# More homes for streamed weights, and loads issued two at a time, in a hybrid decoder layer

## The edit

The ring has 8 buffers instead of 7. The home in the region of the mixed keys opens when the RWKV preparation has ended (`prepared`), not when the RWKV output is kept (`y_kept`). In place of a home that opened at `y_kept`, one in the region of the attention scores opens when attention has ended. From the third load on, SyncE waits for the landing of the load two places ahead. Tensors that stood in these places move: `y1`, `y2`, `merged_t`, `z`, `x_own`, `h_t` to the region of the temporaries, `rk` and `conv_u` over `lora_up`, `en_1` over `conv_raw`, `ones` over the near keys. Copies into `conv_raw` wait for `prepared`, and the load of `x_own` waits for `y_kept`.

```diff
+AHEAD = 2
-RAWS, BESIDE = 7, 2
+RAWS, BESIDE = 8, 2
...
-        ln_wb, e = at("ln_wb", [P, 2, NH // 2, HD], AT_KMIX)
-        y1, e = at("y1", [P, NH // 2, HD], e)
-        y2, e = at("y2", [P, NH // 2, HD], e)
-        rk, e = at("rk", [P, NJ, OWN], e)
+        rk, e = at("rk", [P, NJ, OWN], AT_OWN)
         conv_u, e = at("conv_u", [P, CJ, OWN], e)
...
         mix_raw, e = raw("mix", AT_KMIX)
+        ln_wb, e = at("ln_wb", [P, 2, NH // 2, HD], e)
...
+        tmp[1]["en"], e = at("en_1", [P, SEQ], AT_CONV)
...
+        ones, _ = at("ones", [P, P], AT_KEYS)
...
-        tmp_raw, e = raw("tmp", e)
+        merged_t, e = at("merged_t", [P, 4, 2, OWN], e)
+        z, e = at("z", [P, HALF], e)
+        x_own, e = at("x_own", [P, HALF], e)
+        h_t, e = at("h_t", [P, 4, 2, OWN], e)
...
+        score_raw, e = raw("score", AT_SCORES)
+        gains, e = at("gains", [P, 2, HALF], e)
...
-        homes += [(t, AFTER_ATT, NEVER) for t in att_raws]
+        homes += [(t, AFTER_ATT, NEVER) for t in att_raws + [score_raw]]
         TILE_HOMES = len(homes)
         homes += [(t, p, NEVER) for t, p in zip(rwkv_raws, AFTER_TILE)]
         RWKV_HOMES = len(homes)
-        homes += [(t, stop, NEVER) for t in (tmp_raw, mix_raw)]
+        homes += [(t, A_END, NEVER) for t in (mix_raw,)]
...
             def load(n):
                 i = raw_of[n]
+                if n >= AHEAD:
+                    sp.wait_ge(raw_loaded[raw_of[n - AHEAD]], raw_turn[n - AHEAD])
                 if raw_prev[n] is not None:
                     sp.wait_ge(products_done, slot_mark(raw_prev[n]))
...
                 elif RWKV_HOMES <= i < GATE_HOME:
-                    sp.wait_ge(y_kept, 1)
+                    sp.wait_ge(prepared, NJ)
...
             pool.wait_ge(products_done, marks[AFTER_ATT])
+            g.dma_start(gains[:], gains_in).then_inc(late_loaded, 16)
+            pool.wait_ge(y_kept, 1)
             g.dma_start(x_own[:], x_own_in).then_inc(late_loaded, 16)
-            g.dma_start(gains[:], gains_in).then_inc(late_loaded, 16)
...
                     view = src[:, 0:4 * TAIL].rearrange("p (a b) -> p a b", a=4)
+                    if t > 0:
+                        act.wait_ge(prepared, NJ)
...
                     if t == CONV_T:
+                        act.wait_ge(prepared, NJ)
                         s.copy(conv_raw[:, 0:CJ, TAIL - OWN:TAIL], view).then_inc(unit_read, 1)
```

More of the change, by code:

```diff
@@ L290, in hybrid_layer @@
         q_far = fixed("q_far", [P, AJ - 2, P])
+        AT_CONV = base[0]
         conv_raw = fixed("conv_raw", [P, 3 * CJ, TAIL])
@@ L309, in hybrid_layer @@
         small = fixed("small", [P, 64])
-        ones = fixed("ones", [P, P])
         AT_RW = base[0]
@@ L325, in hybrid_layer @@
         AT_PK = o
-        ln_wb, e = at("ln_wb", [P, 2, NH // 2, HD], AT_KMIX)
-        y1, e = at("y1", [P, NH // 2, HD], e)
-        y2, e = at("y2", [P, NH // 2, HD], e)
-        rk, e = at("rk", [P, NJ, OWN], e)
+        rk, e = at("rk", [P, NJ, OWN], AT_OWN)
         conv_u, e = at("conv_u", [P, CJ, OWN], e)
-        assert e <= AT_PK
+        assert e <= AT_OWN + size([P, NJ * P])
         e = AT_RW
@@ L366, in hybrid_layer @@
             row = {}
-            for name in ("sig_w", "sig_a", "kk", "norm", "k2", "cum", "prev", "ep", "en"):
+            for name in ("sig_w", "sig_a", "kk", "norm", "k2", "cum", "prev", "ep") + ("en",) * (1 - i):
                 row[name], o = at(f"{name}_{i}", [P, SEQ], o)
             tmp.append(row)
+        tmp[1]["en"], e = at("en_1", [P, SEQ], AT_CONV)
+        assert e <= AT_CONV + size([P, 3 * CJ, TAIL])
         e = AT_TMP
@@ L387, in hybrid_layer @@
         AT_DISTANCE = e
-        distance, e = at("distance", [P, 2, KEYS], e)
+        distance, AT_END = at("distance", [P, 2, KEYS], e)
         f_stat, e = at("f_stat", [P, FT, OWN], AT_TMP)
+        y1, _ = at("y1", [P, NH // 2, HD], AT_TMP)
+        y2, _ = at("y2", [P, NH // 2, HD], AT_TMP + size([P, NH // 2, HD]))
         f_tok, e = at("f_tok", [P, 2, 256], e)
         f_silu, e = at("f_silu", [P, 2, 256], e)
-        tmp_raw, e = raw("tmp", e)
+        merged_t, e = at("merged_t", [P, 4, 2, OWN], e)
+        z, e = at("z", [P, HALF], e)
+        x_own, e = at("x_own", [P, HALF], e)
+        h_t, e = at("h_t", [P, 4, 2, OWN], e)
         assert e <= AT_KEYS
@@ L398, in hybrid_layer @@
         assert e <= AT_SCORES
[L399 to L404, removed]
+        score_raw, e = raw("score", AT_SCORES)
+        gains, e = at("gains", [P, 2, HALF], e)
+        assert e <= AT_END
         ps = ctx.enter_context(nc.psum_tensor("ps", [P, 8, SEQ], F))
```

## What the kernel has to compute

```python
def reference(x, ...):                       # x: (1, 512, 1024) float32, DEPTH = 1
    for l in range(DEPTH):
        h = rmsnorm(x, norm_mix_pre[l])
        p_rwkv, p_conv, p_attn, p_gate = jnp.split(h @ w_in[l], IN_SPLITS, axis=-1)
        y_a = rwkv7_time_mix(p_rwkv, ...)    # token shift, lora decays, delta-rule state over 512 tokens
        y_b = short_conv_mix(p_conv, conv_w[l])
        y_c = dilated_attention_mix(p_attn)  # 3 groups of heads, dilations 1, 4, 16
        g_a, g_b, g_c = jnp.split(jax.nn.sigmoid(p_gate), N_BRANCH, axis=-1)
        merged = g_a * (y_a @ wb[:512]) + g_b * (y_b @ wb[512:1024]) + g_c * (y_c @ wb[1024:])
        x = x + rmsnorm(merged @ w_out[l], norm_mix_post[l])
        h = rmsnorm(x, norm_ffn_pre[l])
        gate, up = jnp.split(h @ w_ffn_in[l], 2, axis=-1)
        x = x + rmsnorm((jax.nn.silu(gate) * up) @ w_ffn_out[l], norm_ffn_post[l])
    return x
```

## Baseline

| what | us |
|---|---|
| median of 3 runs | 391.54 (387.39 to 396.91) |
| the profiled execution's own time | 387.42 |
| its span, slowest core (core 4) | 385.9 |
| spans of the 8 cores | 372.4 to 385.9 |
| PE busy | 330.1 (86%) |
| DVE busy | 144.6 (37%) |
| ACT busy | 117.3 (30%) |

### Profiler output for the unedited kernel

How to read it: one execution, slowest core, us unless ns; L and a number is a source line. 1 busy time by engine, 2 the same in 40 slices (tenths; PEclk the granted TensorE clock), 3 DMA queues, 4 the chain that set the end, 5 groups by cost and what they waited for, 6 DMA issues and landing times.

```text
span 385.9 us, 8848 instructions; the slowest of 8 cores (372.4 to 385.9 us)
## 1 busy us (share of the span) xinstructions
PE 330.1 (86%) x3647; PEld 192.1 (50%) x3647; DVE 144.6 (37%) x334; ACT 117.3 (30%) x245; POOL 3.7 (1%) x11
## 2 busy tenths in 40 slices
PE   0898899998799799879999869998969499997772
PEld 0334343447688688768896655433423233332230
DVE  1517465364366136750366624570430200000001
ACT  2313786876302422205630321104210310000002
POOL 1000000000100000000000001000000000000000
PEclk9999999999788788888888877889988789999998
DMA  7999720124800350366647099999999999999970
GB/s 190 320 328 338 251 110 29 80 109 146 265 3 2 121 211 2 118 217 180 258 162 278 25 309 301 340 337 344 339 346 337 342 329 311 334 335 335 341 317 27
DMA packets 13159, 87.45 MB, mean 227 GB/s; under 512 B 1600, under 2 KB 1856, under 8 KB 3136
## 3 DMA queue, kind: packets, MB, share of 16 engines
q1 hardware_dynamic: 12672, 85.31, 65.3%
q0 software_dynamic: 448, 1.57, 1.3%
HBM read 86.62 MB, written 0.26 MB: 225 GB/s over the span
## 4 chain that ended last, share of the span: by engine, by line
PE 62%; DMA 11%; DVE 9%; SPq 6%; issue 6%; ACT 5%; DVEq 0%; ACTq 0%
PE ps L1297 17%; DMA w_raw<-weights 11%; PE ps L1315 10%; SPq L610 6%; PE ps L1308 5%; PE ps L1513 3%; PE ps L1344 3%; PE ps L1490 2%; PE ps L1353 2%; PE ps L1302 2%; PE ps L1369 2%; PE ps L1480 1%; PE ps L1378 1%; PE ps L1545 1%; PE ps L1320 1%
## 5 line engine op out<-in xcount | busy, mean ns | idle before, releaser
L1297 PE MATMUL ps<-xn,w_raw 128*128 128x512 f32 x112 | 49.3, 595 | 1.8 <-DVE xn L957 1.8
L1297 PEld LDWEIGHTS ps<-xn,w_raw 128*128 128x128 f32 x112 | 21.0, 190 | 29.5 <-issue 29.5
L1308 PE MATMUL ps<-xs_own,w_raw 128*64 128x68 f32 (+1 forms) x640 | 25.4, 241 | 2.5 <-ACT rw L661 1.5
L1088 DVE SCALAR_TENSOR_TENSOR f_tok<-ps,small,f_silu 128x256 f32<-128x256 f32 (+1 forms) x6 | 2.8, 461 | 62.5 <-ACT f_silu L779 62.5
L1297 PE MATMUL ps<-xg,w_raw 128*128 128x512 f32 x32 | 16.0, 653 | 10.9 <-DMA w_raw<-weights 10.9
L1308 PEld LDWEIGHTS ps<-xs_own,w_raw 128*64 128x64 f32 x640 | 23.1, 152 | 3.8 <-issue 3.2
L1165 DVE TENSOR_TENSOR tt<-tt,ps 64x128 f32<-64x128 f32 (+1 forms) x48 | 13.8, 287 | 18.0 <-PE ps L1513 17.5
L1315 PE MATMUL ps<-w_raw,h_t 128*64 128x512 f32 x72 | 16.9, 597 | 3.0 <-DMA w_raw<-weights 3.0
L1297 PEld LDWEIGHTS ps<-xg,w_raw 128*128 128x128 f32 x32 | 6.6, 211 | 19.1 <-issue 19.1
L1127 DVE TENSOR_TENSOR mt<-ps,consts 128x256 f32<-128x256 f32 x16 | 6.2, 420 | 24.1 <-PE ps L1490 13.8
L1185 DVE TENSOR_TENSOR state<-state,ps 128x256 f32<-128x256 f32 x7 | 2.9, 421 | 32.2 <-PE ps L1545 32.2
(11 more groups left out here) (264 smaller groups left out, 534.2 us busy)
## 6 DMA issues: line engine op xcount, KB each, us to landing
w_raw<-weights SPq DMA_DIRECT2D x43, 1024.0 KB, 15.4
w_raw_rwkv<-weights SPq DMA_DIRECT2D x12, 1024.0 KB, 16.1
w_raw_xn<-weights SPq DMA_DIRECT2D x6, 1024.0 KB, 13.9
w_raw_att<-weights SPq DMA_DIRECT2D x6, 1024.0 KB, 20.1
x_win<-x_window SPq DMA_DIRECT2D x4, 512.0 KB, 11.3
w_raw_beside<-weights SPq DMA_DIRECT2D x2, 1024.0 KB, 29.9
w_raw_tmp<-weights SPq DMA_DIRECT2D x2, 1024.0 KB, 27.7
w_raw_mix<-weights SPq DMA_DIRECT2D x2, 1024.0 KB, 29.0
```

The source lines that it names most:

```text
L1297: ins = t_.matmul(ps[:, bank(u), 0:many], w[:, c:c + P], given, start=(k == 0), stop=(k == KT - 1))
L1308: ins = t_.matmul(ps[r, bank(u), a * width:(a + 1) * width], w[:, c + r.start:c + r.stop], given, start=(p == first_of_unit[u]), stop=True ...
```

## A guess before measuring

The prediction took the core's DMA queue from 222 us on as the bound. It summed 391.5 - 6.2 - 0.8 + 1 = 385.5 us, less another microsecond for other transfers: 384.5 us, range 377 to 392.

## On the chip

The edit cost 3.8% of the run time.

The kernel after took 402.84 us (median of 5 runs, 398.91 to 403.5), beside 387.55 us for the kernel before in the same comparison (386.42 to 396.91, 5 runs). The ratio is 1.0378, 95% interval 1.0272 to 1.0484: slower, where faster was forecast.

What follows compares the result with a forecast made beforehand.

Steps and rivals of the forecast that it cites:

- The bound: From 222 us to the end: the core's DMA queue sets the time, some 49 loads at about 335 GB/s until 374 us.
- PE has slack after 316 us: Closing products after 316 us: PE is paced by the weight loads, so it does not set the end.
- The homes: Weight loads ahead of 222 us: the eighth buffer and mix home hold two more loads, 2 x 3.1 = 6.2 us less.
- The 50.2 us of SyncE's waits on one product line: SyncE waiting for old products to free homes, cited as showing the queue had room before 222 us, share 0.44 from 200.
- the third home: Score home, open after attention: opens when the queue is already full, changes little, at most 1.6 us less.
- The hold: SyncE's wait for the load two ahead: two in flight carry over 400 GB/s, enough for 335; 0 to 3 us off the gain.
- The other side: Strongest way to slower: two loads don't fill the queue, 305 GB/s, 400 us; slower by over 2% had chance 0.13.
- The extra microsecond: Other transfers, less exposed to a deep queue, may give another microsecond, from 385.5 to 384.5 us.

## Looking back

### Why the prediction was wrong

The main cause of the slowdown is the wait that leaves only two weight loads in flight. Put alone into the kernel before, it moved that kernel's runs from between 387.68 and 399.22 us to between 404.76 and 412.53 (ratio 1.0349, interval 1.0286 to 1.0412), and the DMA rate from 240 to 340 us from 336 to 306 GB/s. With three in flight and all else of the change kept, the rate was 333 GB/s and the kernel was faster than before (ratio 0.9827, interval 0.9725 to 0.993).

- *The bound.* The prediction took the DMA queue from 222 us on as what sets the end, so that the time follows from bytes and rate. In the kernel after this held: from 300 to 372 us the chain that ended last is little but weights landing one after the other, on all eight cores. The share of DMA in that chain, 42% of the span where it was 11%, doesn't mark the slowdown by itself: with three loads in flight, where the kernel was faster than before, it is 45%. The prediction also said that PE has slack after 316 us, paced by loads. In the profile of the kernel before the chain bears this out on six cores. On cores 2 and 3, at a mean granted clock of 0.80 and 0.81 from 300 to 372 us, the chain runs through PE, busy for 71.7 of the 72 us on core 2; the slowest core, core 4, had 0.95 there and 60.1 us.
- *The homes.* A home is a place on chip that a load can land in. With more of them, two more loads ahead of 222 us were to give 6.2 us. The bytes show it in part: core 2 had moved 37.9 MB by 206 us instead of 35.8, two loads more, but the mean of the eight cores was 36.6 instead of 35.6 by then, about one load, and 38.7 instead of 38.4 by 222 us, with several cores of the kernel after at a lower clock. With the new homes and no wait on landings the median was 385.34 us beside 390.95, ranges overlapping; with the homes and three loads in flight the gain was 0.7 to 2.8% by its interval, 2.7 to 10.8 us of 390.95. The term was sound in direction, and its size lies in that interval. The 50.2 us of SyncE's waits on one product line, which the prediction put beside the stretch from 200 to 222 us, lay for 45.0 us ahead of 190 us. What the third home, in the region of the scores, gives was not measured apart.
- *The hold.* This is the step that failed: the cost of holding each load for the landing of the one two ahead. The prediction said that two loads could carry 2.1 MB in 4.7 us plus 0.5 us, over 400 GB/s, and took off 0 to 3 us. 4.7 us was the landing time of a load that met an empty queue. The 0.5 us was no worse than set down: 0.12 us from a landing to the next issue and 0.33 us for the issue, which the landing time already holds. Two loads in flight share the same engines, so each lands later: the median was 6.7 us, and two loads for each 6.8 us are 308 GB/s. Over the some 51 MB that follow 222 us (152 us at 336 GB/s) this makes 152 x 336 / 306 = 167 us, 15 us more, where 0 to 3 had been set down. Measured alone, the hold cost 3.5%, 13.6 us of 390.95.
- *The error in thought.* A least time per load shows that a rate can be held if transfers overlap without a hole. It has no room for the part of a load in which its engines move nothing. With one load in flight that part is plain: 1.05 MB at 208 GB/s is a period of 5.04 us, and at a share of 0.59 the engines are busy for 3.0 us of it and idle for 2.1. A second load in flight should hide 2.1 us behind its 3, if loads were evenly spaced and all engines ended together; the share of 0.94 shows that about 6% stays unhidden. The trace has one completion time for each of the 16 engines of a load, without the engine's name. From 240 to 340 us they lie 0.4 to 0.6 us apart with one load in flight and 1.3 to 1.6 us with two (first to last, medians of the eight cores), and the next load is issued only after the last of them. With three in flight they lie 1.5 to 2.3 us apart and the share is 1.00 all the same. So the engines do end unevenly, and a third load covers it; that this unevenness makes the 6% is argued, as the packets don't name their engine.
- *The other side.* The prediction named a queue that two loads don't fill as its strongest way to a slower kernel, 305 GB/s and 400 us. The measured 306 GB/s and 402.84 us are that case. What was wrong was its weight, 0.13 for slower by over 2%, after the reckoning itself had found "little to spare".
- *The extra microsecond* hoped for from a shallower queue for other transfers was not seen: the load of the core's own x landed in 7.1 us instead of 8.0 on the slowest cores, off the path.

The Trainium skill, page "DMA: Bandwidth & Descriptors", section "Anatomy of one DMA — SWDGE (gpsimd) path", gives a fit for loads issued by GpSimd, about 2.0 us fixed plus the bytes at 436 GB/s, and puts most of the fixed part down to the receipt of the last write; for 1.05 MB that is 4.4 us, as an estimate from that page. The loads here were issued by SyncE and landed in 4.9 us (median on core 7, one in flight), and the 2.1 us of idle engines per load agree in size with its fixed part. Where they lie does not agree: with one load in flight (core 2, 240 to 340 us, medians) a load's first packet started 1.0 us after the issue and its last ended at 4.5 us, the load landed 0.3 us after that, and the next was issued 0.1 us later. So for these loads more of the hole lies ahead of the packets than behind them.

One thing stays open. The hold alone (+3.5%) and the homes with three loads in flight (-1.7%) add up to about +1.7%, while the whole change measured +3.8%, interval 2.7 to 4.8. The outer ends of the two intervals (+4.1 and -0.7) reach 3.4%. Part of the rest may lie between the two comparisons, as the kernel before had a median of 387.55 us beside the whole change and 390.95 us beside the parts. By the medians the parts do add up: 390.95 + 17.8 for the hold - 5.6 for the homes is 403.1 us, beside 402.84. The whole change wasn't run again next to its parts.

### What to carry to other kernels

When loads are held back by the landing of earlier ones, price the hold by the landing time under load: loads in flight x bytes / landing time is the rate. That landing time has to be measured at the depth in question; the 4.7 us of a load alone came out as 6.7 us with two. From the time of a load alone, the rate must stand well over what a free queue moves, not just over it on paper. Here two loads of 1 MB were one too few and three were enough, and with the same homes the third took no more memory, only an earlier issue. Test the pacing apart from the memory it comes with: the extra homes gave a gain that the hold more than ate.

### What the runs showed of the hardware

- The rate against the number of 1.05 MB loads in flight, all eight cores streaming (core 2, 240 to 340 us): 208 GB/s with one, 306 with two, 333 with three, 336 in the deep queue of the kernel before, where a load took up to 37.7 us to land (core 4). Past three, depth gained next to nothing here and lengthened the landing, from a median of 9.2 us to 19.0 (core 2).
- A load that is alone in its core's queue moves 389 to 430 GB/s over the best 2 us of a burst (core 2, 300 to 320 us, four bursts), where the deep queue of the kernel before moves 389 in its best 2 us and 336 on the mean. So the engines of one core can go faster for a stretch than the full queue does; which resource holds them there was not tried. The gain is smaller over all the time that the engines are busy: 208 / 0.59 = 353 GB/s with one in flight. The Trainium skill, page "HBM Reference", section "Specifications (TRN2)", says that two cores share one memory domain, with about 358 GB/s for each when both stream and about 425 when one does. The trace's 336 lies 6% under the first and its bursts come up to about the second; no run here stopped one core of a pair, so that this sharing is the cause isn't shown.
